# Twelve-tile routing chains, combining one step ahead, and six experts cast during the convolution, in a two-layer trunk with mixture of experts

**Trace summary.** How to read it: one execution, slowest core, us unless ns; L and a number is a source line. 1 busy time by engine, 2 the same in 40 slices (tenths; PEclk the granted TensorE clock), 3 DMA queues, 4 the chain that set the end, 5 groups by cost and what they waited for, 6 DMA issues and landing times.

```text
span 2704.4 us, 34699 instructions; the slowest of 8 cores (2668.4 to 2704.4 us)
## 1 busy us (share of the span) xinstructions
PE 1828.9 (68%) x11056; PEld 1009.2 (37%) x11056; DVE 1001.2 (37%) x1996; ACT 825.5 (31%) x1322; POOL 467.3 (17%) x542
## 2 busy tenths in 40 slices
PE   4799076328766665365777788877973399975567
PEld 1244032114433333222245565656421255543223
DVE  3565644522221111434543333333345332323443
ACT  3334411102111111234545555555311122222322
POOL 0000401132111121331300000000011411123233
PEclk8799588659887777577899999989986599996778
DMA  6254462129999999420156777695920299998231
GB/s 175 48 161 111 121 112 46 44 63 185 197 197 188 180 172 178 157 78 16 33 69 84 100 101 102 96 109 89 165 98 16 75 281 286 292 301 240 95 115 63
DMA packets 100599, 354.15 MB, mean 131 GB/s; under 512 B 13344, under 2 KB 25632, under 8 KB 81968
## 3 DMA queue, kind: packets, MB, share of 16 engines
q0 software_dynamic: 45472, 197.78, 43.3%
q1 hardware_dynamic: 52080, 150.79, 16.6%
q10 hardware_dynamic: 2848, 3.15, 0.5%
HBM read 393.61 MB, written 137.95 MB: 197 GB/s over the span
## 4 chain that ended last, share of the span: by engine, by line
PE 47%; DMA 20%; DVE 12%; issue 8%; ACT 8%; another core or an unknown queue 3%; POOL 1%; DVEq 1%; ACTq 0%; SPq 0%; POOLq 0%
PE ps L261 42%; DMA xt<-xnd,xi 10%; DMA ysd<-ysb 5%; PE ps L265 4%; ACT sq L278 2%; DVE gb L299 2%; DMA xt<-xnd,xs 2%; DVE xgC L299 1%; DVE xnb L299 1%; DMA gpd<-gc 1%; DVE q L299 1%; ACT pt L278 1%; ACT L278 1%; ACT gb L278 1%
## 5 line engine op out<-in xcount | busy, mean ns | idle before, releaser
L261 PE MATMUL ps<-xTT,ring 128*128 128x384 bf16 (+1 forms) x2304 | 363.6, 319 | 36.1 <-DVE ysb L305 27.7
L261 PEld LDWEIGHTS ps<-xTT,ring 128*128 128x128 bf16 x2304 | 217.0, 99 | 181.9 <-issue 51.2
L261 PE MATMUL ps<-xgA,w 128*128 128x512 bf16 x768 | 192.2, 406 | 88.2 <-DMA xgA<-gpd 70.2
L265 PE MATMUL ps<-idb,xt 128*128 128x128 bf16 x800 | 72.6, 257 | 216.8 <-DMA xt<-xnd,xi 190.9
L278 ACT ACTIVATE pt<-ps,cst_s 128x512 bf16<-128x512 f32 (+1 forms) x288 | 180.4, 659 | 91.3 <-PE ps L261 84.0
L261 PE MATMUL ps<-ring,hdn 128*128 128x512 bf16 x800 | 200.1, 410 | 0.8 <-DVE hdn L281 0.8
L261 PE MATMUL ps<-xgD,wh 128*128 128x512 bf16 x512 | 139.1, 421 | 82.5 <-DVE q L299 55.0
L261 PE MATMUL ps<-sq,ones_bf 128*128 128x512 bf16 x256 | 112.1, 443 | 109.2 <-ACT sq L278 90.9
L265 PE MATMUL ps<-cst_s,gb 128*128 128x128 f32 x256 | 59.4, 409 | 168.2 <-DVE gb L299 151.9
L261 PE MATMUL ps<-xgC,ring 128*128 128x512 bf16 x512 | 164.5, 474 | 4.6 <-DVE xgC L299 3.6
L278 ACT ACTIVATE sq<-h 128x512 bf16<-128x512 f32 x192 | 113.4, 624 | 172.0 <-PE ps L261 122.2
(11 more groups left out here) (210 smaller groups left out, 2755.9 us busy)
## 6 DMA issues: line engine op xcount, KB each, us to landing
ring<-w_moe POOLq DMA_DIRECT2D x48, 1024.0 KB
ysd<-ysb SPq DMA_DIRECT2D x96, 512.0 KB
w<-w_moe POOLq DMA_DIRECT2D x48, 1024.0 KB
ring<-w SPq DMA_DIRECT2D x48, 1024.0 KB
ysd<-zt SPq DMA_DIRECT2D x19, 512.0 KB
xnd<-xrow SPq DMA_DIRECT2D x32, 256.0 KB
yT<-h SPq DMA_DIRECT2D x32, 256.0 KB
h<-xP SPq DMA_DIRECT2D x14, 512.0 KB
```

The costliest lines, as they stand in the source:

```text
L261: return self.op('pe', lambda e: e.matmul(out, lhsT=lhsT, rhs=rhs, start=start, stop=stop, **kw), ins=[lhsT, rhs], outs=[out], inc=inc)
L265: return self.op('pe', lambda e: e.transpose(out, in_, ident), ins=[in_, ident], outs=[out])
```

**Starting point.**

| | before |
|---|---|
| time, median of 3 runs | 2704.12 us (2691.53 to 2707.1) |
| the profiled execution | 2705.48 us, span 2704.4 us |
| spans of the cores | 2668.4 to 2704.4 us, clock 0.822 to 0.828 |
| TensorE busy | 1828.9 us, 68% |
| VectorE busy | 1001.2 us, 37% |
| ScalarE busy | 825.5 us, 31% |
| GpSimd busy | 467.3 us, 17% |
| chain that ended last | TensorE 47%, DMA 20%, VectorE 12%, ScalarE 8% |

**Task.**

```python
for i in range(DEPTH):                       # 2 layers
    xn = rms_norm(h, g_mix[i])
    mix = conformer_conv(xn, ...) if i % 2 == 0 else moba_attention(xn, ...)
    h = h + mix
    h = h + hier_moe(rms_norm(h, g_ffn[i]), ...)   # top group, top 2 of its 4 experts
    ple_gate = jax.nn.sigmoid(rms_norm(h, g_ple[i]) @ ple_w_gate[i])
    h = h + ple_gate * (p[i] @ ple_w_proj[i])
```

**Modification.** Phase A issues six experts' casts (even experts 4 to 14 of layer 0), three transfers with each of six chunks; the convolution of a chunk runs four chunks behind its projection instead of two, with a fourth buffer; the zeroing DMA moves to ScalarE's queue; and the norm of the next block is issued one block ahead. Layer 0 then loads those six experts as bf16 on SyncE's queue.

Routing runs over the first twelve tiles in one chain and the last four in another, in place of four chains of four. The combine weights are computed in a function apart (`wts`), the last of them after the index work, and all copies of transposed rows are on ScalarE. The count for the overflow is read by the engines before the experts instead of after them.

In phase C, scaling and adding the two gathered rows (`prep`) is issued a step before the transposes (`combine`), squares (`sqs`) a step before their sums (`ssum`), and the norm in halves.

```diff
+PRE0 = (4, 6, 8, 10, 12, 14)
-        casts = [(l, e, j) for l in (1,) for e in range(NE) for j in range(3)]
+        casts = [(l, e, j) for l in range(2) for e in (range(NE) if l else PRE0) for j in range(3)]
...
-                for c in range(2, NC8 + 2):
+                for c in range(2, NC8 + 4):
                     if c < NC8:
                         for tt in range(NTT):
                             pw1(c, tt)
                         regroup(c)
                         zero(4)
-                    if c - 1 < NC8:
-                        build(c - 1)
-                    conv(c - 2)
+                        for _ in range(3):
+                            if len(casts) > NE * 3:
+                                pump(1)
+                    if 3 < c < NC8 + 3:
+                        build(c - 3)
+                    if c >= 4:
+                        conv(c - 4)
...
-                        if l:
+                        if l or e in PRE0:
                             S.dma('sp', ring[e % NBR][:, j * NIN:(j + 1) * NIN], w16[l][e, :, j * NIN:(j + 1) * NIN],
...
                 tile_fn(1)
                 front(0)
+                xnorm(0)
                 tile_fn(2)
                 front(1)
-                back(0)
+                xnorm(1)
+                rows(0)
+                front(2)
+                rows(1)
+                xnorm(2)
+                back(0, 12)
+                wts(0, 12)
                 tile_fn(3)
...
                 load_w(2)
-                front(2)
-                back(1)
+                rows(2)
                 front(3)
-                back(2)
-                back(3)
+                back(12, 4)
+                xnorm(3)
+                rows(3)
...
+                def prep(i):
+                    if i < 16:
+                        g = gb[:, i % 3]
+                        S.act(g[:, 0, :], g[:, 0, :], AF.Copy, scale=wcomb[:, 0, i:i + 1])
+                        S.stt(g[:, 0, :], g[:, 1, :], wcomb[:, 1, i:i + 1], g[:, 0, :], ALU.mult, ALU.add)
                 def combine(i):
...
-                    S.act(g[:, 0, :], g[:, 0, :], AF.Copy, scale=wcomb[:, 0, i:i + 1])
-                    S.stt(g[:, 0, :], g[:, 1, :], wcomb[:, 1, i:i + 1], g[:, 0, :], ALU.mult, ALU.add)
...
+                        if more and co in (0, 5, 6, 7):
+                            prep(4 * tt + {0: 7, 5: 8, 6: 9, 7: 10}[co])
+                        if late and co in (1, 2):
+                            sqs(tt - 1, co - 1)
+                        if late and co == 4:
+                            norm(tt - 1, nxt.xg, 'g_mix', 1, 1)
+                        if more and co in (3, 4):
+                            sqs(tt + 1, co - 3)
                         pg = next_ps()
                         pp = next_ps()
```

More of the change, by code:

```diff
@@ L588, in phase_A @@
                 w1 = sb("w1", [128, 4, 2, NC8, 128], BF16, p2)
-                gp = sb("gp", [128, 3, 4, TT], BF16, p2)
+                gp = sb("gp", [128, 4, 4, TT], BF16, p2)
                 sg = sb("sgA", [128, 2, TT], F32, p2)
@@ L639, in regroup @@
                 def regroup(c):
-                    S.dma('sp', gpd[c], gp[:, c % 3], outs=[("gpd", 0, 1, c, c + 1)])
+                    S.dma('sp', gpd[c], gp[:, c % 4], outs=[("gpd", 0, 1, c, c + 1)])
                     for i in range(4):
@@ L661, in conv, with rms0 @@
                             stats(g - 1)
+                def rms0(tt):
+                    rms_tile(tt, 'g_mix', 0, lambda k: xn(k, tt * TT, TT))
+                rms0(0)
                 for tt in range(NTT):
-                    rms_tile(tt, 'g_mix', 0, lambda k, t1=tt: xn(k, t1 * TT, TT))
+                    if tt + 1 < NTT:
+                        rms0(tt + 1)
                     for c in range(2):
@@ L760, in phase_B @@
                 xrow = sb(f"xrow_{l}", [128, 3, D], BF16, rc)
-                lT = sb(f"lT_{l}", [128, 2, TT], F32, rc)
+                lT = sb(f"lT_{l}", [128, 1, TT], F32, rc)
                 Mall = sb(f"Mall_{l}", [128, 16, 16], BF16, rc)
@@ L777, in phase_B @@
[L777 to L788, removed]
@@ L800, in phase_B @@
-                X2 = T("r_X2", [128, 4, 16])
-                X3 = T("r_X3", [128, 4, 16])
+                NB = 12
+                lb2 = T("r_lb", [128, 16, 20])
+                R = {}
+                R["m"] = T("r_m", [128, NB])
+                R["dd"] = T("r_d", [128, NB, 4])
+                R["oh"] = T("r_oh", [128, NB, 4])
+                R["tq"] = T("r_tq", [128, NB, 4])
+                R["mq"] = T("r_mq", [128, NB])
+                R["eg"] = T("r_eg", [128, NB, 4])
+                R["se"] = T("r_se", [128, NB])
@@ new lines, in phase_B @@
+                R["gw"] = T("r_gw", [128, NB])
+                R["tmp"] = T("r_tmp", [128, NB, 4, 4])
+                R["sel"] = T("r_sel", [128, NB, 4])
+                R["m1"] = T("r_m1", [128, NB])
+                R["eq1"] = T("r_eq1", [128, NB, 4])
+                R["sel2"] = T("r_sel2", [128, NB, 4])
+                R["m2_"] = T("r_m2", [128, NB])
+                R["eq2"] = T("r_eq2", [128, NB, 4])
+                R["d21"] = T("r_d21", [128, NB])
+                R["e21"] = T("r_e21", [128, NB])
@@ new lines, in phase_B @@
+                R["den"] = T("r_den", [128, NB])
+                R["w1_"] = T("r_w1", [128, NB])
+                R["w2_"] = T("r_w2", [128, NB])
+                R["A1"] = T("r_A1", [128, NB, 4, 4])
+                R["A2"] = T("r_A2", [128, NB, 4, 4])
+                R["Q"] = R["tmp"][:].rearrange("p t g e -> p t (g e)")
+                R["X1"] = T("r_X1", [128, NB, 16])
+                R["sf"] = T("r_sf", [128, NB, 2])
+                R["se2"] = T("r_se2", [128, NB, 2])
+                R["ok2"] = T("r_ok2", [128, NB, 2])
@@ L802, in phase_B @@
+                R["ov2"] = T("r_ov2", [128, NB, 2])
+                R["s1"] = T("r_s1", [128, NB, 2])
+                R["pf"] = T("r_pf", [128, NB, 2])
+                R["ri"] = T("r_ri", [128, NB, 2])
+                R["X2"] = T("r_X2", [128, NB, 16])
+                R["X3"] = R["X1"]
+                isl = sb(f"r_isl_{l}", [128, 16, 2], I32, rc)
                 dump = T("o_dump", [128, 1])
@@ L809, in bc, with first_of, xnorm, rows @@
                 def bc(ap, n):
-                    return ap.unsqueeze(2).to_broadcast([128, 4, n])
-                def first_of(t):
-                    S.tt('dve', tq[:], t, desc.unsqueeze(1).to_broadcast([128, 4, 4]), ALU.mult)
+                    return ap.unsqueeze(2).to_broadcast([128, ap.shape[1], n])
+                def first_of(t, tq, mq, nt):
+                    S.tt('dve', tq[:], t, desc.unsqueeze(1).to_broadcast([128, nt, 4]), ALU.mult)
                     S.reduce(mq[:], tq[:], ALU.max)
                     S.tt('dve', t, tq[:], bc(mq[:], 4), ALU.is_equal)
+                def xnorm(tt):
+                    for c in range(NC8):
+                        S.stt(xnb[:, tt % 2, c, :], h[:, c, tts(tt)], P('g_ffn', l * 8 + c), rstd[:], ALU.mult, ALU.mult)
+                def rows(tt):
+                    for i4 in range(4):
+                        i = tt * 4 + i4
+                        pb = next_ps()[:].bitcast(BF16)
+                        for c in range(NC8):
+                            S.transpose(pb[:, c * 128:(c + 1) * 128], xnb[:, tt % 2, c, i4 * 128:(i4 + 1) * 128], idb[:])
+                        S.copy('act', xrow[:, i % 3, :], pb)
+                        S.dma('sp', xnd[i * 128:(i + 1) * 128, :], xrow[:, i % 3, :], outs=[("xnd", 0, 1, i, i + 1)])
                 def front(tt):
@@ L826, in front, with back @@
                     S.act(rstd[:], rt[:], AF.Exp, scale=-0.5)
-                    S.tt('dve', lT[0:20, tt % 2, :], pT_[0:20, :], rstd[0:20, :], ALU.mult)
+                    S.tt('dve', lT[0:20, 0, :], pT_[0:20, :], rstd[0:20, :], ALU.mult)
                     pl = next_ps()
                     for i4 in range(4):
-                        S.transpose(pl[:, i4 * 20:(i4 + 1) * 20], lT[0:20, tt % 2, i4 * 128:(i4 + 1) * 128],
+                        S.transpose(pl[:, i4 * 20:(i4 + 1) * 20], lT[0:20, 0, i4 * 128:(i4 + 1) * 128],
                                     cst[0:20, CO['ident']:CO['ident'] + 20])
-                    S.tt('dve', lb2[:, tt % 2], pl[:, 0:80].rearrange("p (t n) -> p t n", n=20),
+                    S.tt('dve', lb2[:, tt * 4:tt * 4 + 4], pl[:, 0:80].rearrange("p (t n) -> p t n", n=20),
                          rb.unsqueeze(1).to_broadcast([128, 4, 20]), ALU.add)
[L834 to L838, removed]
+                def back(t0, nt):
+                    T1 = slice(t0, t0 + nt)
+                    V = {k_: v_[:, 0:nt] for k_, v_ in R.items()}
+                    (m, dd, oh, tq, mq, eg, tmp, sel, m1, eq1, sel2, m2_, eq2, A1, A2, Q, X1, sf, se2, ok2, ov2, s1, pf, ri, X2) = (
+                        V[k_] for k_ in ('m', 'dd', 'oh', 'tq', 'mq', 'eg', 'tmp', 'sel', 'm1', 'eq1', 'sel2', 'm2_', 'eq2', 'A1',
```

(105 more changed lines are left out.)

32 lines of the change are left out of this document (6 added, 26 removed).

**After the run.** The kernel now needs 4.0% less time.

| | before | after |
|---|---|---|
| time, median of 4 runs each | 2705.61 us (2691.53 to 2707.7) | 2591.58 us (2585.14 to 2610.27) |
| the profiled execution's slowest core | 2704.4 us (core 3) | 2584.1 us (core 7) |
| spans of the cores | 2668.4 to 2704.4 us | 2534.4 to 2584.1 us |
| TensorE busy | 1828.9 us | 1762.7 us |
| VectorE busy | 1001.2 us | 939.0 us |

The ratio is 0.960, with a 95% interval of 0.954 to 0.966. The experiments ran on other chips of the same kind, so they are compared by their ratio to the kernel before, run on the same chip, and by lengths of stages. Executions in the chip's slower state, in which one die takes over 1% longer at a lower clock, are left out of the times, which leaves two to four for each kernel; the trace of the kernel without the casts is from an execution that counts as slow, though its 2512.2 us lie between that kernel's two fast times.

The account below looks back on a forecast made before the run. It took DMA to bound layer 0's experts, with TensorE waiting in routing and combining; 60 + 40 + 95 - 25 = 170 us less gave 2535 us, range 2460 to 2630 us.

Parts of the forecast that it names:

- The experts of layer 0, 60 us less: Layer 0's DMA-bound experts: 11.7 us less per expert read as bf16, 70 us at most for six, 60 taken.
- Routing, 40 us less: Routing in both layers: three of four chains become one that runs earlier; 20 us saved in each layer.
- Combining, 95 us less: Combining, both layers: preparing one step ahead hides most of TensorE's 152 us wait before transposes; 95 us saved.
- The casts' price: Convolution stage: eighteen casts, some 140 us of DMA time, mostly fit unused DMA time; 25 us charged.
- the way to a slower kernel: All 140 us of casts exposed in convolution, experts and combining giving only 60 and 50: 2734 us; chance of slower 0.03.
- the DMA engines' unused share, 180 us of 330: Convolution stage: about 180 us of DMA time unused in 330, set against eighteen casts of some 140 us.
- A cast, put at up to 8 us: From attention: 48 casts share 396 us of DMA time, so one costs up to 8 us.

**Why the prediction was right in direction and 57 us too low in time.**

It said 2535 us, 170 us less, and 2460 to 2630 as the range; the kernel took 2591.58 us, 114 us less than the 2705.61 of before. Four of its steps can be set beside the stages.

The experts of layer 0, 60 us less: right, 59.7 us, though not all of it for the reason given. Six of sixteen experts read as bf16 took traffic out of a stage in which the DMA engines are 0.99 busy. That stage took 493 us before, 433 after, and 484 in the changed kernel without the casts: reading bf16 gave 51 us, and 9 us came without it.

Routing, 40 us less: near as a sum, 41.8 us over both layers, by luck in part, and wrong in its reason. The 41.8 us are the difference between the slowest cores of two executions, core 3 and core 7; core 7 by itself gained 20 us and core 3 94 us. The gain was put down to the merged chains; with four chains and the old places of the row stores put back, the two stages of the slower die's core 7 grew by only 11 us, and the time could not be told from that of the change. On core 3, whose die doesn't set the end, they grew by 51 us. The rest, 9 us on core 7 and 42 on core 3, came with the other moves around routing, and which of them was not taken apart.

Combining, 95 us less: right in its mechanism and too small, 149.7 us. This is the main cause of the measured gain. With the scaling and adding of gathered rows put back directly before the transposes, one change alone, the two stages grew again by 119 us and the kernel took 1.012 of the time of before instead of 0.960; the other 31 us came with the squares a step ahead and the norm in halves, which were not taken apart. The estimate counted TensorE's idle time alone. With less of it TensorE also kept the higher granted clock for longer (0.81 instead of 0.74 over the last stage, and 0.73 with the scaling and adding put back), and the same gate matmuls and transposes took 34 us less busy time.

The casts' price, "I charge 25 us": this is the step that failed. The convolution lost 128.6 us, close to the 140 us that the way to a slower kernel had set as the most. The step took the DMA engines' unused share, 180 us of 330, as free room, so that the casts would fill it and delay only what stands behind them on GpSimd. Two rows of the kernel before, the stretch that was counted and the convolution up to its last sums (the last two columns are the DMA share and GB/s):

```profile
140.00:470.00 330.00, 233.45 (x988) 95.12 (x986) 182.00 (x198) 99.83 (x147) 43.97 (x46) 0.84 0.45 109
90.00:273.00 183.00, 174.64 (x774) 75.90 (x775) 110.74 (x44) 68.38 (x103) 4.06 (x8) 0.95 0.44 120
```

The stretch runs 200 us past the last sums; up to them about 102 us were unused. A cast, put at up to 8 us, took more: one at a time, and with nothing else on SyncE's queue, casts landed after 8.6 to 9.4 us, and with two in flight most were issued 10 to 12 us apart. But above all the convolution hands every chunk through DRAM, and it needs its half-MB stores back quickly. Beside two casts in flight such a store took 19 to 44 us, and with the zeroing on SyncE, where four zeroing transfers stood ahead of it, one waited from 181 to 277 us, the casts' end; after the casts, behind three, one took 4 us. In those 96 us SyncE's queue passed 1292 packets and the casts' 1317 larger ones, which took 92.6% of the DMA engines' time. Four chunks of lag and four buffers don't cover that: in that run VectorE waited 97 us for a buffer that a store still read, and TensorE 71 us for VectorE.

There is a second way by which the slow stores reach TensorE. The zeroing transfers went to ScalarE's queue, and ScalarE has to wait in order for their semaphores: with the zeroing back on SyncE and the casts kept, the convolution's last sums ended at 351.5 us instead of 401.6, without the casts at 243.8 instead of 274.0. The prediction didn't price that line of the diff at all. The Trainium skill says in "DMA: Bandwidth & Descriptors", section "Issuing engines are not separate DMA queues", that issuing from several engines saves only the issuing time, since all transfers end on the same 16 DMA engines. The runs agree that the convolution gained nothing by it, and add a cost: ScalarE stood in the issue of four transfers for up to 55.16 us. Without any casts the last sums ended at 274.0 us even so, against 273.0 before, so the casts, not the new order of the convolution, are the cause of the loss.

Taken together, the casts cost 128 us in the convolution and gave back 51 us in the experts. Without them the kernel reached 0.936 of the time of before, and with the zeroing moved back as well 0.922, where the whole change reached 0.960. With one cast in flight instead of two, and the zeroing on SyncE, it reached 0.939: the stores landed in 14 to 29 us and the last sums ended at 289 to 300 us, but the casts then held the weights of the next step. The time stayed within the range by luck: the loss in the convolution, 104 us more than was charged, was half made up by combining, which gave 55 us more than was counted.

**What to carry to other kernels.**

A DMA share of 0.45 isn't room for 0.55 more: before filling it, look for the small transfers that a chain of work waits for in that stage, and price their landing time beside the new traffic and behind what stands ahead of them on their own queue. Do not issue a DMA from an engine that evicts PSUM unless its semaphore is sure to be free, because the engine waits in order. Work that stands between a gather and a transpose on TensorE's path is worth moving one step ahead, and where idle time goes the clock may rise too, so the gain can be more than the idle time.

**What the runs showed of the hardware.**

Beside two casting transfers in flight the other DMA queues moved slowly, packet for packet with the casts. From 195 to 240 us of the changed kernel, in which a store of half a MB took 44 us, GpSimd's queue (q0, the casts), SyncE's (q1, the store and the loads of the chunk before) and ScalarE's (q10, the zeroing) passed these packets, MB and shares of the DMA engines' time:

```profile
q0 software_dynamic: 579, 4.22, 85.7%
q1 hardware_dynamic: 558, 0.90, 7.2%
q10 hardware_dynamic: 578, 1.12, 6.5%
```

The Trainium skill says in "DMA: Bandwidth & Descriptors", section "Queues, rings and completion order", that a DMA engine takes turns between the queues by whole packets. The nearly equal counts agree with that, and the casts' packets, the largest, had most of the time. What stands ahead on the same queue counts too: with the zeroing on SyncE a store was held for 96 us, in which ten more casts, each of 2 MB in and 1 MB out, were issued, and SyncE's queue passed 2.66 MB, the store's half MB last. With one cast in flight six stores took 14 to 29 us, and after the casts one took 4 us.

The two dies drifted apart at about the same granted clock (0.838 and 0.835): after the change the medians of their spans are 2539.5 and 2579.0 us, before it they were 2689.8 and 2677.6. Most of these 40 us lie in routing, and on another chip the later die was the other one. With four routing chains and the old places of the row stores both dies took nearly the same time again (medians of 2577.6 and 2588.1 us), so the order of routing has to do with it; whether the long chain or the row stores do it, and by what path on one die alone, was not shown.
